# Final results in place of x, weight loads at each slot's release, split first norm, sink as a 129th key, and new slot positions

## The diff under test

Eight things change. The final norm writes its rows over x, and the output DMAs read x. The three constant loads that GpSimd issued ahead of its walk through the steps move to one step inside the walk, and the first three weight loads and the loads of `a1` and `a2` get other conditions. In the first feed-forward's norms of `a0`, `a1`, `a2` VectorE does every second square. In the norm of `a0` GpSimd does four of the eight rows, from a product x * g formed ahead; ScalarE does a square of a constant first. In the order, `a0`'s third group moves behind `a1`'s norm. The sink is written into the scores as a 129th key. The projection `k` waits for its input row by row. In the mixer the steps `N`, `gm`, the squares of y, `ln` and the squares of the second tile's norm take other slots.

```diff
@@ attention
-        for lag, step in ((3, ("X", n)), (4, ("N", n)), (6, ("T", n)), (7, ("M", n)), (8, ("gm", n)), (8, ("PV", n)),
-                          (9, ("sq", ("y", n), 0)), (9, ("sq", ("y", n), 1)), (10, ("st", ("y", n), 0)),
+        for lag, step in ((3, ("X", n)), (3, ("N", n)), (6, ("T", n)), (6, ("gm", n)), (7, ("M", n)), (8, ("PV", n)),
+                          (10, ("sq", ("y", n), 0)), (10, ("sq", ("y", n), 1)), (11, ("st", ("y", n), 0)),
                           (11, ("rs", ("y", n))), (12, ("ap", ("y", n)))):
@@ projections
-    slots[base + 10].append(("ln", t))
+    slots[base + 6].append(("ln", t))
@@ mixer_slots
-    slots[b - 3] += [("sq", ("nm", t1), 0)]
-    slots[b - 2] += [("st", ("nm", t1), 0), ("sq", ("nm", t1), 1)]
-    slots[b - 1] += [("st", ("nm", t1), 1), ("rs", ("nm", t1))]
+    slots[b - 2] += [("sq", ("nm", t1), 0)]
+    slots[b - 1] += [("st", ("nm", t1), 0), ("sq", ("nm", t1), 1)]
+    slots[b] += [("st", ("nm", t1), 1), ("rs", ("nm", t1))]
...
-    for key, c in ((("n2", t0), 60), (("n2", t1), e + 2)):
+    for key, c in ((("n2", t0), 62 if p == 1 else 60), (("n2", t1), e + 2)):
@@ new
+FIRST_DVE = 4
+def SQ_BY_DVE(key, part):
+    return key[0] == "n1" and key[1] in ("a0", "a1", "a2") and part % 2 == 1
@@ build_order
-    order += flat(whole_norm(("n1", "a0"))) + by_tile["a0"][:3]
-    order += flat(whole_norm(("n1", "a1"))) + by_tile["a1"][:1]
+    order += flat(whole_norm(("n1", "a0"))) + by_tile["a0"][:2]
+    order += flat(whole_norm(("n1", "a1"))) + by_tile["a0"][2:3] + by_tile["a1"][:1]
@@ build_program
+    xg = p_sb.rearrange("p b h k -> p (b h k)")[:, 0:(8 - FIRST_DVE) * 384].rearrange("p (r t) -> p r t", t=384)
@@ program_sp
             if t == "a1":
-                sp.wait_ge(wf_in[1], 16)
+                sp.wait_ge(x_in["a0_3"], 32)
             else:
-                sp.wait_ge(x_in["a1"], 16)
+                sp.wait_ge(wf_in[2], 16)
...
                     sp.h.dma_start(out=outT_d[d * 128:(d + 1) * 128, e0 - 128:e0 - 128 + n],
-                                   in_=ost[:, outs % 4, 0:n]).then_inc(o_out[outs % 4], 16)
+                                   in_=x_sb[:, d, e0 - 128:e0 - 128 + n]).then_inc(o_out, 16)
@@ program_pool
+            if key == ("n1", "a0"):
+                pool.wait_ge(a_rs, 1)
+                for r in range(FIRST_DVE, 8):
+                    pool.h.tensor_tensor(h_sb[:, r, 0:384], xg[:, r - FIRST_DVE, :], rs_sb[:, 0, 0:384], ALU.mult).then_inc(g_h, 1)
...
         for i, (_, _, u, _) in enumerate(firsts):
-            if i:
+            if i == 1:
+                pool.wait_ge(x_in["a0_0"], 32)
+            if i == 2:
+                pool.wait_ge(x_in["a0_3"], 32)
+            load(u)
+            if i == 1:
+                pool.wait_ge(c_cvec, 16)
                 pool.wait_ge(x_in["a0_2"], 32)
-            load(u)
-        pool.wait_ge(c_cvec, 16)
-        pool.wait_ge(d_con, 1)
-        pool.wait_ge(p_up, 9)
-        pool.h.dma_start(out=brow_sb[0:1, :], in_=brow_d).then_inc(c_brow, 16)
-        pool.h.dma_start(out=tri_sb[:, :, :], in_=tri_d).then_inc(c_tri, 16)
-        pool.h.dma_start(out=ws_sb[:, :, :], in_=wsT_d).then_inc(c_ws, 16)
+                pool.wait_ge(x_in["a0_3"], 32)
+                for c0, c1, src in x_pieces("a0"):
+                    pool.h.tensor_tensor(xg[:, :, c0:c1], src[:, FIRST_DVE:8, :],
+                                         cvec_sb[:, G1 + FIRST_DVE:G1 + 8].unsqueeze(2).to_broadcast([128, 8 - FIRST_DVE, c1 - c0]),
+                                         ALU.mult).then_inc(g_xg, 1)
+        pool.wait_ge(g_xg, 2)
         for i, step in enumerate(ORDER):
...
+            if step == ("up", 0, 7, "a0"):
+                pool.wait_ge(p_up, NO[step])
+                pool.wait_ge(d_con, 1)
+                pool.h.dma_start(out=brow_sb[0:1, :], in_=brow_d).then_inc(c_brow, 16)
+                pool.h.dma_start(out=tri_sb[:, :, :], in_=tri_d).then_inc(c_tri, 16)
+                pool.h.dma_start(out=ws_sb[:, :, :], in_=wsT_d).then_inc(c_ws, 16)
@@ program_pe, k
-            normed(t)
             b, pk = next_m(("k", t))
             for d in range(8):
+                pe.wait_ge(*AP_DONE["nm", t][d])
                 m = pe.h.matmul(pk[:, 0:n], w[:, d, :], hm_sb[:, d, 0:n], start=d == 0, stop=d == 7)
@@ program_act
+        act.h.activation(lrs_sb[:, 0:1], eps_sb[:, :], AF.Square)
         for step in ORDER:
@@ program_dve, ap
                     elif kind == "nf":
-                        if outs[0] >= 4:
-                            dve.wait_ge(o_out[outs[0] % 4], 16 * (outs[0] // 4))
-                        dest = ost[:, outs[0] % 4, c0:c1]
-                        outs[0] += 1
+                        dest = src[:, r, :]
@@ program_dve, new
+        def sq(step):
+            _, key, part = step
+            if not SQ_BY_DVE(key, part):
+                return
...
+            dve.wait_ge(p_st, SQ_AFTER[key, part])
+            for c0, c1, src in x_pieces(key[1]):
+                m = dve.h.tensor_tensor(sq_sb[:, SQ_SLOT[key, part], c0:c1], src[:, part, :], src[:, part, :], ALU.mult)
+            m.then_inc(d_sq, 1)
@@ program_dve, shifted
             dve.wait_ge(d_pick, i)
+            dve.h.tensor_copy(s4[:, :, 128], sink_sb[:, half, :]).then_inc(d_sk, 1)
...
-            dve.h.tensor_reduce(nmx_sb[:, half, :], s4[:, :, 0:128], AX.X, ALU.max, negate=True).then_inc(d_mx, 1)
+            dve.wait_ge(d_sk, i)
+            dve.h.tensor_reduce(nmx_sb[:, half, :], s4[:, :, 0:129], AX.X, ALU.max, negate=True).then_inc(d_mx, 1)
             dve.wait_ge(d_mx, i)
-            dve.h.tensor_tensor(nm_sb[:, half, :], nmx_sb[:, half, :], nsink_sb[:, half, :], ALU.min).then_inc(d_nm, 1)
-            dve.wait_ge(d_nm, i)
             if n >= 2:
                 dve.wait_ge(g_pn, n - 1)
-            p = p_sb[:, n % 2, 4 * half:4 * half + 4, :]
-            dve.h.tensor_tensor(p[:, :, 128], nm_sb[:, half, :], nsink_sb[:, half, :], ALU.subtract)
-            dve.h.tensor_tensor(p[:, :, 0:128], s4[:, :, 0:128],
-                                nm_sb[:, half, :].unsqueeze(2).to_broadcast([128, 4, 128]), ALU.add).then_inc(d_sc, 1)
+            dve.h.tensor_tensor(p_sb[:, n % 2, 4 * half:4 * half + 4, :], s4[:, :, 0:129],
+                                nmx_sb[:, half, :].unsqueeze(2).to_broadcast([128, 4, 129]), ALU.add).then_inc(d_sc, 1)
```

More of the change, by code:

```diff
@@ L236, in build_program @@
     sink_sb = sb("sink_sb", [128, 2, 4], F32)
-    nsink_sb = sb("nsink_sb", [128, 2, 4], F32)
     nmx_sb = sb("nmx_sb", [128, 2, 4], F32)
-    nm_sb = sb("nm_sb", [128, 2, 4], F32)
     den_sb = sb("den_sb", [128, 8], F32)
@@ L252, in build_program @@
     xh = yr_sb.rearrange("p b k t -> p (b k t)")[:, 0:1024].rearrange("p (k t) -> p k t", k=8)
-    ost = yr_sb.rearrange("p b k t -> p (b k t)").rearrange("p (s t) -> p s t", s=4)
+    xg = p_sb.rearrange("p b h k -> p (b h k)")[:, 0:(8 - FIRST_DVE) * 384].rearrange("p (r t) -> p r t", t=384)
     wm2 = wm_sb[:, 0:2, :].rearrange("p s (c w) -> p s c w", c=8)
@@ L269, in build_program @@
     d_v, d_bns, d_mv = [semaphore(n) for n in ("d_v", "d_bns", "d_mv")]
-    d_vn, d_pick, d_mx, d_nm, d_sc = [semaphore(n) for n in ("d_vn", "d_pick", "d_mx", "d_nm", "d_sc")]
+    d_vn, d_pick, d_mx, d_sc = [semaphore(n) for n in ("d_vn", "d_pick", "d_mx", "d_sc")]
     d_den, d_rd, d_mk, d_g1 = [semaphore(n) for n in ("d_den", "d_rd", "d_mk", "d_g1")]
-    d_yg, d_wo, d_far = [semaphore(n) for n in ("d_yg", "d_wo", "d_far")]
-    g_pn, g_yg, g_ap = [semaphore(n) for n in ("g_pn", "g_yg", "g_ap")]
+    d_yg, d_wo, d_far, d_sq, d_sk = [semaphore(n) for n in ("d_yg", "d_wo", "d_far", "d_sq", "d_sk")]
+    g_pn, g_yg, g_ap, g_xg, g_h = [semaphore(n) for n in ("g_pn", "g_yg", "g_ap", "g_xg", "g_h")]
     wf_in = [semaphore(f"wf_in{i}") for i in range(NWF)]
@@ L278, in build_program @@
     x_in = {k: semaphore(f"x_in_{k}") for k in ("a0_0", "a0_1", "a0_2", "a0_3", "a1", "a2", "2", "3")}
-    o_out = [semaphore(f"o_out{i}") for i in range(4)]
+    o_out = semaphore("o_out")
     c_cvec, c_bp, c_ws, c_tri, c_far, c_pick, c_brow, c_bv, c_sink = [
@@ L306, in build_program @@
             ring = (slots[-1] + 1) % 4
+    SQ_DONE, sq_n = {}, {a_sq: 0, d_sq: 0}
+    for step in ORDER:
+        if step[0] == "sq":
+            sem = d_sq if SQ_BY_DVE(step[1], step[2]) else a_sq
+            sq_n[sem] += 1
+            SQ_DONE[step[1], step[2]] = (sem, sq_n[sem])
     AP_DONE, rows_d, rows_g = {}, 0, 0
@@ L315, in build_program @@
             else:
+                if step[1] == ("n1", "a0"):
+                    rows = rows[:FIRST_DVE]
                 AP_DONE.setdefault(step[1], []).extend((d_ap, rows_d + i + 1) for i in range(len(rows)))
                 rows_d += len(rows)
+                if step[1] == ("n1", "a0"):
+                    AP_DONE[step[1]] += [(g_h, i + 1) for i in range(8 - FIRST_DVE)]
     RS_KEYS = [step[1] for step in ORDER if step[0] == "rs"]
@@ L431, in program_sp @@
```

(27 more changed lines are left out.)

## The program it belongs to

```python
x = x + 0.5 * swiglu(rmsnorm(x, g1), w_gate1, w_up1, w_down1)      # d_model 1024, d_ff 2816
proj = rmsnorm(x, gm) @ w_in + b_in                                 # q 512, k 128, v 128, u 512, z 512
# attention: 8 query heads, 2 key heads, head_dim 64, window 128, one learned sink per head
m = maximum(max(scores), sink)
p = exp(scores - m); p = p / (sum(p) + exp(sink - m)); y_attn = p @ v
# gMLP: u * (causal W_s @ layernorm(gelu(z)) + b_s), chunks of 128, 8 groups of 64
y = concat(rmsnorm(y_attn), rmsnorm(y_gmlp))
x = x + y @ w_out + b_out
x = x + 0.5 * swiglu(rmsnorm(x, g2), w_gate2, w_up2, w_down2)
out = rmsnorm(x, g_final)
```

## Where the time went without the edit

| What | Value |
|---|---|
| time, median of 3 runs | 1315.78 us (1310.24 to 1316.28) |
| profiled execution, its own time | 1317.16 us |
| span of its slowest core (core 0) | 1315.5 us |
| spans of the cores | 1300.0 to 1315.5 us |
| TensorE matmul busy | 1200.6 us, 91% |
| VectorE busy | 523.8 us, 40% |
| ScalarE busy | 415.9 us, 32% |
| GpSimd busy | 191.8 us, 15% |
| mean granted TensorE clock of core 0 | 0.975 |
| TensorE share of the chain that ended last | 72% |
| VectorE idle before final-norm rows, until an output DMA | 19.8 us in 10 waits |

### Profiler output for the unedited kernel

One profiled execution on the slowest core, in us unless ns is written; L12 is line 12 of the kernel. 1 busy time (PEld: TensorE's weight loads), 2 busy tenths in 40 slices (PEclk: granted clock), 3 DMA queues, 4 the chain that ended last, 5 costly groups with the idle time before them and its releaser, 6 DMA issues.

```text
span 1315.5 us, 17629 instructions; the slowest of 8 cores (1300.0 to 1315.5 us)
## 1 busy us (share of the span) xinstructions
PE 1200.6 (91%) x6316; PEld 589.3 (45%) x6408; DVE 523.8 (40%) x931; ACT 415.9 (32%) x568; POOL 191.8 (15%) x220
## 2 busy tenths in 40 slices
PE   5769999999899899998999997999998999989985
PEld 1336656655444344444444443444443444434444
DVE  2312232235335633366543367334655411321235
ACT  3411001122345421555223653225562122112213
POOL 0000100000011430114300115201241000000000
PEclk9879999999999999999999999999998999989988
DMA  7156934433366335744254743547342444644533
GB/s 161 43 91 136 180 55 75 71 67 54 63 94 101 67 54 91 115 79 78 50 90 67 124 74 67 82 78 114 65 83 38 71 74 77 108 86 70 102 72 129
DMA packets 37123, 111.54 MB, mean 85 GB/s; under 512 B 4016, under 2 KB 10672, under 8 KB 37040
## 3 DMA queue, kind: packets, MB, share of 16 engines
q0 software_dynamic: 24080, 92.65, 42.7%
q1 hardware_dynamic: 11728, 17.21, 4.2%
q10 hardware_dynamic: 1232, 0.56, 0.2%
HBM read 194.65 MB, written 8.39 MB: 154 GB/s over the span
## 4 chain that ended last, share of the span: by engine, by line
PE 72%; DVE 7%; ACT 6%; issue 6%; DMA 5%; POOL 3%; DVEq 0%; ACTq 0%; SPq 0%; POOLq 0%
PE psf L578 20%; PE psf L554 19%; PE psf L558 17%; PE psm L750 4%; PE psm L604 2%; PE psm L661 2%; PE psm L684 2%; DMA outT<-yr_sb 2%; DMA wm_sb<-win 2%; POOL pn_sb L470 1%; DVE hm_sb L919 1%; ACT L817 1%; PE psm L673 1%; DVE yr_sb L919 1%; DVE den_sb L1007 1%
## 5 line engine op out<-in xcount | busy, mean ns | idle before, releaser
L554 PE MATMUL psf<-h_sb,wf_sb 128*128 128x512 bf16 (+1 forms) x1546 | 349.7, 365 | 23.3 <-DMA wf_sb<-wup 13.2
L558 PE MATMUL psf<-h_sb,wf_sb 128*128 128x512 bf16 (+1 forms) x1571 | 347.6, 364 | 0.8
L578 PE MATMUL psf<-a_sb,wf_sb 128*128 128x512 bf16 (+2 forms) x1582 | 320.6, 360 | 14.2 <-DVE x_sb L939 6.9
L930 DVE TENSOR_TENSOR a_sb<-silu_sb,psf 128x512 bf16<-128x512 bf16 (+1 forms) x198 | 127.1, 642 | 467.0 <-PE psf L558 356.4
L554 PEld LDWEIGHTS psf<-h_sb,wf_sb 128*128 128x128 bf16 x1584 | 153.2, 98 | 184.5 <-issue 38.4
L578 PEld LDWEIGHTS psf<-a_sb,wf_sb 128*128 128x128 bf16 x1606 | 158.4, 99 | 167.9 <-issue 29.5
L817 ACT ACTIVATE silu_sb<-psf 128x512 bf16<-128x512 f32 (+1 forms) x198 | 111.0, 561 | 372.9 <-PE psf L554 372.4
L558 PEld LDWEIGHTS psf<-h_sb,wf_sb 128*128 128x128 bf16 x1584 | 156.0, 99 | 161.3 <-issue 4.2
L939 DVE SCALAR_TENSOR_TENSOR x_sb<-psf,x_sb 128x512 f32<-128x512 f32 (+1 forms) x152 | 90.6, 603 | 168.6 <-PE psf L578 164.7
L461 POOL DMA_DIRECT2D wf_sb<-wup x88 | 47.4, 540 | 550.7 <-PE psf L558 367.5
L817 ACT ACT_TABLE_LOAD x39 | 50.0, 1283 | 130.0 <-PE psf L554 129.6
(11 more groups left out here) (83 smaller groups left out, 748.3 us busy)
## 6 DMA issues: line engine op xcount, KB each, us to landing
wf_sb<-wup POOLq DMA_DIRECT2D x88, 512.0 KB, 5.7
wf_sb<-wdn POOLq DMA_DIRECT2D x31, 704.0 KB, 7.1
wm_sb<-win POOLq DMA_DIRECT2D x28, 512.0 KB, 6.6
wm_sb<-wout POOLq DMA_DIRECT2D x16, 512.0 KB, 6.0
outT<-yr_sb SPq DMA_DIRECT2D x24, 256.0 KB, 3.3
x_sb<-xT SPq DMA_DIRECT2D x2, 2048.0 KB, 20.6
x_sb<-xT SPq DMA_DIRECT2D x2, 1536.0 KB, 8.3
outT<-yr_sb SPq DMA_DIRECT2D x16, 128.0 KB, 2.0
```

What stands on the lines that cost most here:

```text
L554: m = pe.h.matmul(pg[:, 0:n], w[:, 0, d, :], h_sb[:, d, c0:c0 + n], start=d == 0, stop=d == 7)
L558: m = pe.h.matmul(pu[:, 0:n], w[:, 1, d, :], h_sb[:, d, c0:c0 + n], start=d == 0, stop=d == 7)
L578: m = pe.h.matmul(po[:, 0:n], w[:, l, k * 128:(k + 1) * 128], a_sb[:, l, c0:c0 + n], start=l == 0, stop=l == 10)
L930: dve.h.tensor_tensor(a_sb[:, lf % 11, c0:c0 + n], silu_sb[:, g % 2, 0:n], BANK["up", g][:, 0:n], ALU.mult).then_inc(d_a, 1)
```

## A guess before measuring

TensorE was taken to bound the kernel, the change only shortening its waits and the slower stretches after them. Start 10, final norm 13, end 3 and mixer 9 sum to 35 us, so 1281 us, range 1265 to 1297 us.

## On the chip

The kernel now needs 2.9% less time.

The changed kernel took 1276.82 us (median of 4 runs, 1275.70 to 1277.62) against 1316.03 us for the kernel before in the same comparison: a ratio of 0.9713, with a 95% interval of 0.9684 to 0.9742. That is 38 us less, of which the interval leaves 34 to 42 us. Ratios and medians leave out a few slow runs, in which the cores of one die ran longer at a lower granted clock. The profiled execution took 1275.70 us, the span of its slowest core (core 0 again) is 1273.9 us.

A forecast was written before the change was run, and what follows sets the result against it.

The forecast's parts named there:

- The refills: Start: each weight refill goes out when its slot is free, constants no longer ahead; about 7 us less of a 13.2 us wait.
- The split first norm: Start: splitting the norm of `a0` gives 3 us more, mostly from four rows going to GpSimd.
- The final norm: Final norm: written in place, nothing waits for an output, so TensorE's stall and slower matmuls behind it go; 13 us.
- 3 us at the end: Very end: VectorE's last waits for outputs leave the chain; an estimate of 3 us.
- The mixer: Mixer: `k` row by row, shorter score waits and the earlier `N` together save 9 us.
- 4 for `k`: Mixer: `k` row by row saves perhaps 4 of its 8.6 us.
- little for the sink: Mixer: score waits of 13.7 us shrink a little, as one short VectorE instruction and its hand-over go.
- some for the earlier row sums: Mixer: the earlier `N` should help the transposes; no separate size given.
- the forecast's rival: Mixer: new slots make VectorE wait for exponentials, holding feed-forward banks; 42 us over 32 steps, leaving 1323 us; slower 0.03.

## Looking back

### Why the prediction was right, and which steps of it were not

The kernel got 38 us faster (ratio 0.9713), and 1281 us had been forecast against 1276.8 measured. The main cause is that two stalls of TensorE went, of 13.2 and 6.0 us on the slowest core, together with the matmuls at a lower granted clock behind them (0.50 and 0.70), and that TensorE's many short waits in the mixers got shorter. Writing the final norm over x took 13.4 us off when done alone. Issuing the weight refills as their slots come free took 11.4 us off alone, and 13.5 us of the stretch where it acts, from the start to the tenth gated product of the first feed-forward. With the mixer's steps put back to their old places in the order, the sink as a key and the row-by-row `k` shortened the two mixers by 15.1 us (724.6 to 709.5 in the median core); the new places gave 4.2 us back, which leaves the changed kernel's 10.9. 13.4 + 13.5 + 10.9 = 37.8 us; it is a sum over stretches of different runs, and so good to a few us.

- **The refills: right in mechanism, too small.** About 7 us had been counted for an earlier issue. The issue did move 6.7 us when this was done alone, but TensorE also went on sooner after it, 6.4 us instead of 11.1 us, and the first eight matmuls took 1.46 instead of 2.72 us, at a granted clock of 1.00 instead of 0.50. The stretch fell by 13.5 us. The load now goes out without two more refills and three constants beside it, which is the likely reason for the 6.4 us, argued and not shown. The Trainium skill says in "DMA: Bandwidth & Descriptors", section "Issuing engines are not separate DMA queues", that DMAs of all issuers run on the same 16 engines and interleave. The two landings agree with it, 6.4 us by itself and 11.1 us beside the others, though no run here kept the earlier issue and let the three go together.
- **The split first norm: wrong.** It had been counted as 3 us of gain. With rows and squares put back on one engine each in the changed kernel, the total stayed the same (ratio to the kernel before 0.9695, against 0.9713 with the split), and the start to the tenth gated product took 65.9 instead of 67.9 us. VectorE's rows took 1.19 us instead of 0.34 us while GpSimd multiplied beside it, and one of its squares 2.1 instead of 0.42 us, so that two engines took 5.8 us for the products that one does in 5.4, on all eight cores. The step that failed took the four rows given to GpSimd as time saved. The Trainium skill, "SBUF — State Buffer", section "SBUF: two separate sides", gives the rule: VectorE and GpSimd hold a pair of ports exclusively for a whole instruction, which also meets VectorE instructions with two SBUF inputs against a GpSimd one that reads SBUF. The trace of the kernel before with the new slot positions alone agrees: a minimum of four numbers from SBUF took 2.05 us and ended with GpSimd's 1.91 us product, and a subtraction with one operand in PSUM took 0.68 us beside the next one.
- **The final norm: right.** The forecast said that VectorE, held by output DMAs, stops TensorE for 6.01 us. 13 us for the stall and the clock behind it and 3 us at the end had been counted, 16 us; done alone it gave 13.4 us. From the 176th to the 198th gated product, where the final norm of the first two tiles runs, TensorE then had no wait in 119.0 us, the same as in the full change; in the median core that stretch fell by 10.3 us and the end behind it by 3.1. On the core that was profiled as slowest in both kernels, the fall was 20.5 us (1315.5 - 1124.5 = 191.0 to 1298.8 - 1128.3 = 170.5), in the median core 13.4 us: the stall was a different length on each core.
- **The mixer: the sum right, its parts not.** 9 us had been counted: 4 for `k`, little for the sink, some for the earlier row sums. Both mixers together fell by 10.9 us. The sink as a key alone gave 5.1 us there in the median core, more than the forecast's "a little": it removed the two short instructions, one of which had stood for up to 2.1 us, and the score waits fell from 13.7 to 6.3 us. Three cores gained more, core 0 13.1 us, with the same waits: there the granted clock stood at 0.5 for 10 us of the stretch, on the other five for 24 to 27 us. `k` row by row lowered its wait from 8.6 to 1.9 us; it was not run alone, but with the steps at their old places the mixers of the change took 10.0 us less than with the sink alone (709.5 and 719.5), and of their steps in that stretch only `k` differs. The shorter wait is 6.7 of the 10.0 us; the time at the lower clock fell as well, from 23.9 to 15.4 us.
- **The slots (the places of the mixer's steps in the order): the forecast's rival was real, but small.** The strongest way to the other side had been that the new places of the steps would make VectorE wait for each exponential, 42 us in all. It does wait in the changed kernel, 15.3 us in 8 waits ahead of half of its 16 row sums, where the same kernel with the old places has none of them. The new places alone made the kernel before 11 us slower; in the changed kernel they cost 4.2 us of the mixers. They removed TensorE's waits for GpSimd's normalized probabilities (7.3 us) but brought 7.0 us more for the masked ones. With the new places alone, TensorE's waits in the mixers grew by only 1.2 us in all in the median core: most of that loss is slower matmuls, with the granted clock at 0.5 for 37.5 instead of 20.5 us. What the forecast had as a gain here was a loss that the sink and `k` more than paid for.

One of the waits for masked probabilities in the changed kernel reads as follows in its timeline (both products have two operands in SBUF):

```profile
449.75 5.56 DVE L1054 TENSOR_TENSOR pc_sb<-pc_sb,tri_sb 128x1024 bf16<-128x1024 bf16 x2
450.09 1.91 POOL L501 TENSOR_TENSOR yr_sb<-yr_sb,cvec_sb 128x1024 f32<-128x1024 f32 x1
452.14 2.62 POOL L505 TENSOR_TENSOR hm_sb<-yr_sb,rs_sb 128x1024 bf16<-128x1024 f32 x1
452.71 0.64 PE L755 MATMUL psm<-pc_sb,v_sb 128*64 128x512 bf16 x2 [3.77 <-DVE pc_sb L1054]
```

Two products that take 1.28 us elsewhere take 5.56 us beside GpSimd's two, and TensorE stands for 3.77 us. The new places of the steps put this pair side by side; how much of their 4.2 us it makes up is not shown.

What stays open: why `x` for the first norm is squared later on some cores in the changed kernel (the last pieces at 17.0 us on core 0, at 13.8 us on core 1). The second weight load is now issued at 8.7 us, while x is still arriving, and may be in its way; that was not run. The first gated product comes at 30.4 us in the changed kernel and at 29.1 us without the split, but at 27.0 us before, so most of this delay comes with the new load conditions or the new order. Neither of these was run alone, nor was ScalarE's early square.

### What to carry to other kernels

A stall of the matmul engine costs its length and the slow matmuls behind it: price both, from the rows behind the stall. Look for the buffer whose release the stall waits for, since a result that can be written in place needs no release at all. Work given to GpSimd beside VectorE was no gain here, where VectorE's instructions had two operands in SBUF: look how long VectorE's own instructions take while it runs. And of several rearrangements made together, run each alone: here one that lost 11 us alone, and about 4 within the change, was hidden under a gain of 38.

### What the runs showed that was not expected

- Parts of the change were not additive. The new slots cost 10.9 us of the mixers in the kernel before and 4.2 us in the changed one, while TensorE's waits there grew by only 1.2 us (47.4 to 48.6) and 1.0 us (32.6 to 33.6; medians of eight cores, gaps over 0.15 us). In the kernel before they raised the time at a granted clock of 0.5 from 20.5 to 37.5 us, and half of that rise is 8.5 us; in the changed kernel it is 15.4 us with either slots. Why the clock behaves so differently in the two is open.
- A VectorE instruction on four numbers per partition took 2.05 us, 13 times its 0.16 us, while GpSimd worked on SBUF; that was the largest single item of the longest score wait, 3.84 us, in the kernel before with the new slots alone.
- A weight load issued by itself let TensorE go on 6.4 us later; the first of three issued together behind three small loads took 11.1 us, on the slowest core of each kernel.
